# A quarter of each low part made on GpSimd, in the stage of the half-width experts

**Profile.** The page is one execution under the profiler, slowest core; times in us unless marked ns, Lnnn a source line. Parts: engine busy times, 40 slices in busy tenths (PEclk is TensorE's granted clock), DMA queues, the critical chain, the costliest instruction groups (busy, mean ns, idle before and its releaser), DMA issues.

```text
span 1787.6 us, 25825 instructions
## 1 busy us (share of the span) xinstructions
PE 1704.8 (95%) x9974; PEld 1374.2 (77%) x9974; DVE 1371.5 (77%) x1235; ACT 1090.9 (61%) x1082; POOL 50.5 (3%) x100
## 2 busy tenths in 40 slices
PE   5999999899999998988999999999999999999997
PEld 2999999699999785666677776777677766788785
DVE  5656667577677588579789878897988888887886
ACT  1444544543333455487777777786867768767774
POOL 0200000001010000000000000000000000000000
PEclk9999999999999999999999999999999999999999
DMA  9976655268788431279889989898999899999993
GB/s 348 325 242 217 212 190 191 94 216 298 262 298 288 142 119 48 71 284 394 310 289 388 337 317 366 326 372 309 381 336 383 297 355 379 382 346 341 361 352 132
DMA packets 245612, 504.89 MB, mean 282 GB/s; under 512 B 11360, under 2 KB 83200, under 8 KB 245504
## 3 DMA queue, kind: packets, MB, share of 16 engines
q1 hardware_dynamic: 230224, 458.26, 71.4%
q0 software_dynamic: 12032, 43.00, 6.6%
q10 hardware_dynamic: 3248, 2.17, 0.4%
HBM read 502.34 MB, written 1.05 MB: 282 GB/s over the span
## 4 chain that ended last, share of the span: by engine, by line
PE 72%; DVE 17%; issue 6%; ACT 4%; DMA 1%; ACTq 0%; DVEq 0%
PE ps L1327 18%; PE ps L1331 13%; DVE wlo L1535 10%; PE ps L968 9%; PE ps L972 9%; PE ps L975 9%; PE ps L1375 3%; ACT whi L587 2%; PE ps L1040 2%; PE ps L1305 2%; PE ps L1420 2%; PE ps L1023 1%; PE ps L1094 1%; PE ps L1118 1%; DMA xs<-x 1%
## 5 line engine op out<-in xcount | busy, mean ns | idle before, releaser
L1535 DVE TENSOR_TENSOR wlo<-raw,whi 128x2048 fp32r<-128x2048 f32 x428 | 967.3, 2287 | 251.2 <-ACT whi L587 250.5
L587 ACT ACTIVATE whi<-raw 128x2048 fp32r<-128x2048 f32 x428 | 807.4, 1911 | 195.2 <-PE ps L972 85.5
L1327 PE MATMUL ps<-whi,ahi 128*128 128x512 f32 x896 | 296.3, 407 | 1.6 <-issue 0.9
L1331 PE MATMUL ps<-wlo,ahi 128*64 128x512 f32 (+1 forms) x896 | 258.9, 396 | 20.2 <-DVE wlo L1535 20.0
L968 PE MATMUL ps<-ahi,whi 128*128 128x256 f32 x832 | 238.7, 287 | 1.7 <-DVE alo L1594 1.7
L972 PE MATMUL ps<-alo,whi 128*128 128x256 f32 x832 | 236.1, 284 | 0.0
L975 PE MATMUL ps<-ahi,wlo 128*128 128x256 f32 x832 | 236.0, 284 | 0.0
L1331 PEld LDWEIGHTS ps<-wlo,ahi 128*64 128x64 f32 (+1 forms) x896 | 136.3, 155 | 94.9 <-DVE wlo L1535 34.3
L1327 PEld LDWEIGHTS ps<-whi,ahi 128*128 128x128 f32 x896 | 164.9, 189 | 46.8 <-issue 10.8
L968 PEld LDWEIGHTS ps<-ahi,whi 128*128 128x128 f32 x832 | 159.8, 192 | 4.9 <-issue 3.5
L972 PEld LDWEIGHTS ps<-alo,whi 128*128 128x128 f32 x832 | 159.9, 192 | 0.3
(11 more groups left out here) (249 smaller groups left out, 2122.2 us busy)
## 6 DMA issues: line engine op xcount, KB each, us to landing
raw<-l_exp_w_gate SPq DMA_DIRECT2D x112, 1024.0 KB, 7.7
raw<-l_exp_w_up SPq DMA_DIRECT2D x112, 1024.0 KB, 8.4
raw<-l_exp_w_down SPq DMA_DIRECT2D x112, 1024.0 KB, 7.1
raw<-l_w_in SPq DMA_DIRECT2D x42, 1024.0 KB, 6.0
mraw<-mod_w POOLq DMA_DIRECT2D x80, 512.0 KB, 5.4
raw<-l_ffn_w_gate SPq DMA_DIRECT2D x14, 1024.0 KB, 5.1
raw<-l_ffn_w_up SPq DMA_DIRECT2D x14, 1024.0 KB, 6.5
raw<-l_ffn_w_down SPq DMA_DIRECT2D x14, 1024.0 KB, 5.8
```

The source lines that it names most:

```text
L587: act.activation(whi[s % SPL][:, :], raw[s % RAW][:, :], ACT.Copy).then_inc(hi_done, 1)
L1327: ins = pe.matmul(dst, stat, whi[s % SPL][:, a:a + BANK], start=start, stop=False, skip_group_check=True)
L1331: ins = pe.matmul(dst, stat, wlo[s % SPL][:, a:a + BANK], start=False, stop=stop, skip_group_check=True)
L1535: dve.tensor_tensor(wlo[s % SPL][:, :], raw[s % RAW][:, :], whi[s % SPL][:, :].bitcast(F32), ALU.subtract).then_inc(lo_done, 1)
```

**Timings so far.**

- median of 3 runs: 1787.22 us
- the profiled execution: 1789.28 us, span 1787.6 us, granted clock 0.986
- PE busy: 1704.8 us, 95%
- DVE busy: 1371.5 us, 77%
- ACT busy: 1090.9 us, 61%
- POOL busy: 50.5 us, 3%, all before 700 us
- HBM read: 502.34 MB, 282 GB/s over the span
- chain that ended last: PE 72%, DVE 17%, issue 6%, ACT 4%, DMA 1%

**Reference program.**

```python
def swiglu(h, w_gate, w_up, w_down):
    return (jax.nn.silu(h @ w_gate) * (h @ w_up)) @ w_down

def moe_swiglu(h, router_w, w_gate, w_up, w_down):
    """Top-2-of-8 experts; weights = softmax over the two selected logits (Mixtral)."""
    logits = (h @ router_w).astype(jnp.float32)
    top_val, top_idx = lax.top_k(logits, TOP_K)
    top_w = jax.nn.softmax(top_val, axis=-1)
    gates = jnp.sum(jax.nn.one_hot(top_idx, N_EXPERTS, dtype=jnp.float32) * top_w[..., None], axis=-2)
    y = jnp.zeros_like(h)
    for e in range(N_EXPERTS):          # w_gate[e], w_up[e]: (1024, 3584), w_down[e]: (3584, 1024)
        y = y + gates[..., e:e + 1] * swiglu(h, w_gate[e], w_up[e], w_down[e])
    return y
```

**Modification.** The tiles from number `M_MOE + 3` to the last one before the experts of 128 tokens, 247 of 428, are "shared": VectorE subtracts only columns 0 to 1535, and GpSimd subtracts columns 1536 to 2047 of the same tile with an instruction of its own and a counter of its own, `lo_pool`. Whoever waited for the low part now waits for both counters: TensorE before the products with it, ScalarE before it writes over the high part, and the fetch before it writes over the raw tile. GpSimd's loop stands behind its DMA issues.

```diff
+SHARED = M_MOE + SPL
+SHARED_END = tile_of(FIRST_M, 0)
+DVE_PART = 1536
+
+
+def shared(s):
+
+    return SHARED <= s < SHARED_END
...
             def fetch(s, rr, src, dims):
 
                 waits(sp, lo_done, s - RAW + 1 + 6 * rr)
+                if shared(s - RAW):
+                    sp.wait_ge(lo_pool, s - RAW - SHARED + 1)
...
             with pool.Fori(0, 6) as v:
                 fetch_vector(1, v)
+            for s in range(SHARED, SHARED_END):
+                pool.wait_ge(hi_done, s + 1)
+                pool.wait_ge(w_used, s - SPL + 1)
+                pool.tensor_tensor(wlo[s % SPL][:, DVE_PART:TILE], raw[s % RAW][:, DVE_PART:TILE],
+                                   whi[s % SPL][:, DVE_PART:TILE].bitcast(F32), ALU.subtract).then_inc(lo_pool, 1)
...
                 waits(act, lo_done, s - SPL + 1 + 6 * rr)
+                if shared(s - SPL):
+                    act.wait_ge(lo_pool, s - SPL - SHARED + 1)
...
             def ready(s, rr=0):
 
                 pe.wait_ge(lo_done, s + 1 + 6 * rr)
+                if shared(s):
+                    pe.wait_ge(lo_pool, s - SHARED + 1)
...
                 waits(dve, w_used, s - SPL + 1 + 6 * rr)
-                dve.tensor_tensor(wlo[s % SPL][:, :], raw[s % RAW][:, :], whi[s % SPL][:, :].bitcast(F32),
+                n = DVE_PART if shared(s) else TILE
+                dve.tensor_tensor(wlo[s % SPL][:, 0:n], raw[s % RAW][:, 0:n], whi[s % SPL][:, 0:n].bitcast(F32),
                                   ALU.subtract).then_inc(lo_done, 1)
```

More of the change, by code:

```diff
@@ L300, in build @@
         lo_done = sem("lo_done")
+        lo_pool = sem("lo_pool")
         hi_used = sem("hi_used")
```

**Estimate beforehand.** TensorE, 99 and 97% busy, was taken to bound the kernel. Low part 2.86 plus other work 0.34 gave 3.20 us a tile against 3.04, +39 us on 247 tiles, taken as +25: 1812 us, range 1764 to 1865.

**Effect.** The edit cost 5.2% of the run time.

The median of four runs went from 1787.37 to 1880.42 us (1877.16 to 1881.97), a ratio of 1.052 with a 95% interval of 1.0507 to 1.0533. The prediction had 1812 us and a range up to 1865 us: slower was right, the size was not.

The account below looks back on a forecast made before the run.

Parts of the forecast that it names:

- The passes in line: Low part of a shared tile: VectorE's 1.72 us and GpSimd's 1.14 us add to 2.86 us instead of 2.29.
- GpSimd's pass: GpSimd's 512 columns of a shared tile: assumed at half VectorE's pace, 1.14 us, as no row showed its arithmetic.
- VectorE's own part: VectorE's 1536 columns of a shared tile: cut to three quarters of 2.29 us, 1.72 us, on 247 tiles.
- taking a middle: Total over 247 shared tiles: the upper part of the middle, +25 us, was taken where the full sum gave +39.
- VectorE's other work: VectorE outside the low parts, 1000 to 1200 us: 22.1 us, or 0.34 us a tile.
- the discount: Shared tiles: +25 us instead of +39, since other work done beside GpSimd would still fit under TensorE's 3.04 us.
- the pace before: Kernel before, 1000 to 1200 us: 66 tiles in 200 us, 3.04 us a tile, bounded by TensorE.
- The other side: Shared tiles: GpSimd ends within VectorE's 1.72 us, TensorE loses low-part waits; some 20 us less, 1767 us; faster 0.29.

**Why slower was right and the size too small.**

**The main cause, shown.** GpSimd's subtraction of 512 columns and VectorE's of 1536, each with both inputs in SBUF (where `raw`, `whi` and `wlo` lie), ran one after the other, not side by side: they usually took 2.80 and 2.23 us, against 1.26 and 1.74 us at the shortest. Without any work on GpSimd, the last quarter of the low part left out, the kernel took 1763.1 us. With a subtraction of the same size on GpSimd, on buffers that nobody else touches and with a result that nobody waits for, it took 1871.7 us. So 108.6 us come from the hold-up alone; the change, with GpSimd doing the quarter itself, took 1880.4 us, 8.7 us more. The shorter VectorE pass gives back 24.3 us of this against the kernel before, 1787.4 us, and the net is +93.

**The passes in line, as the prediction added them up.** Its 2.86 us for a tile's low part are VectorE's pass and GpSimd's one after the other. No row of the kernel before shows that they take turns, since GpSimd does nothing there; the runs show it. The shortest and the usual length are 1.26 and 2.80 us on GpSimd for 512 columns, 1.74 and 2.23 us on VectorE for 1536. Taking turns did not need the same buffers: with separate buffers the durations were the same (1.26 and 2.80 us on GpSimd, a mean of 2.28 us on VectorE in both kernels). With GpSimd only writing zeros, for 1.49 us a tile and waited for by all, VectorE's pass stayed at 1.76 us and the kernel took 1765.9 us. So neither the hand-over nor GpSimd's writes held VectorE's subtraction up; that leaves GpSimd's subtraction. It differs from a fill by its reading and by its arithmetic, which were not tried apart.

**Term mis-sized: GpSimd's pass.** The prediction assumed half of VectorE's pace for it, 1.14 us for 512 columns, which no run shows; undisturbed it took 1.26 us. That alone is 0.12 us on 247 tiles, 30 us. A plain quarter takes the time to be in proportion to the columns, and it was not: 256 columns took 0.72 us and 512 took 1.26, so 0.54 us for the second 256, which leaves an estimate of 0.18 us (0.72 less 0.54) for no column at all. VectorE's own part in the prediction has the same fault, smaller: three quarters of 2.29 us are 1.72, and it took 1.76, which is 0.04 us on 247 tiles, 10 us.

**Step that failed: taking a middle.** Adding VectorE's part, GpSimd's and VectorE's other work (0.34 us a tile), the prediction got 3.20 us a tile against 3.04, +39 us. It then took +25, because the other work might hide beside GpSimd and what stays under TensorE's pace would cost little. Two thirds of that work did run beside GpSimd, as shown below, and the discount was still not there to take. Measured, the tiles went by at (1597.2 - 765.3) / 246 = 3.38 us (first and last start of GpSimd's passes) against 3.01 before (744 us for 247 tiles): 0.37 us a tile, 91 us in the stage. Of the 66 us between +25 and these 91, the discount is 14 us, GpSimd's pass 30, VectorE's part 10, the pace before (3.01 and not 3.04) 7, and some 5 are left between 3.36 and 3.38 us.

Worked out afterwards from the shortest passes measured, the same sum comes within 0.08 us of the pace in all runs in which GpSimd reads:

| run | VectorE + GpSimd + other, us | sum | pace of a tile |
|---|---|---|---|
| before | 2.29 + 0 + 0.34 | 2.63 | 3.01 |
| 256 columns on GpSimd | 2.02 + 0.72 + 0.34 | 3.08 | 3.11 |
| 512 on GpSimd, other buffers, not waited for | 1.76 + 1.26 + 0.34 | 3.36 | 3.34 |
| the change | 1.76 + 1.26 + 0.34 | 3.36 | 3.38 |
| all 2048 on VectorE, 512 more in the background | 2.29 + 1.26 + 0.34 | 3.89 | 3.81 |

The third and the last pace are (1593.4 - 770.7) / 246 and (1708.3 - 770.7) / 246. In the kernel before, where TensorE was busy 99 and 97% of the two windows, the sum of 2.63 us lies under the pace of 3.01 and doesn't show.

**What of the other work is held up.** Here are groups of the kernel before from 1000 to 1450 us:

```profile
L2092 DVE TENSOR_TENSOR hhb<-arena,hhb 128x256 fp32r<-128x256 f32 x25 | 10.5, 419 | 0.0
L2087 DVE TENSOR_TENSOR arena<-arena,ps 128x256 f32<-128x256 f32 x24 | 10.0, 416 | 1.9 <-ACT arena L884 1.9
...
L2017 DVE TENSOR_SCALAR arena<-cst,acc 128x128 f32<-128x128 f32 x4 | 1.2, 341 | 0.0
```

These are the same in the kernel after:

```profile
L2115 DVE TENSOR_TENSOR hhb<-arena,hhb 128x256 fp32r<-128x256 f32 x22 | 20.1, 914 | 0.0
...
L2110 DVE TENSOR_TENSOR arena<-arena,ps 128x256 f32<-128x256 f32 x22 | 9.1, 415 | 10.2 <-ACT arena L904 10.2
L2040 DVE TENSOR_SCALAR arena<-cst,acc 128x128 f32<-128x128 f32 x4 | 5.2, 1348 | 0.0
```

The subtraction with both inputs in SBUF went from 0.42 to 0.91 us, and the scaling by a scalar (`TENSOR_SCALAR`) from 0.34 to 1.35; the product with one input in PSUM (`ps`, where TensorE writes its results) stayed at 0.42. The one that VectorE started at 1107.09 us in the kernel after took 0.41 us inside GpSimd's pass from 1105.52 to 1108.33, and of all 41 from 770 to 1600 us none took over 0.423 us; those of 512 columns with an input in PSUM took 0.68 to 0.69 us before and after. In the kernel before, 57.5 us of VectorE's busy time from 770 to 1510 us went to instructions that read PSUM. That is 0.23 us a tile, two thirds of its other work, and such work did run beside GpSimd. So the close fit of the full sum is in part luck. It counts as taking turns what doesn't, and it leaves out the 0.10 to 0.15 us by which, as estimated above, passes that follow each other overlap: from 1114.07 to 1122.46 us VectorE made three low parts in strict turns with GpSimd and started one every 2.77 us, which is even under TensorE's 3.01. What brings the pace from there to 3.38 us are losses that the sum doesn't name, such as waits between the engines; how they split was not tried and stays open.

**The other side did not come about.** The faster case needed the passes side by side. Its price was right: with VectorE's part shortened and nothing on GpSimd the kernel took 1763.1 us, where 1767 was named.

**What to carry to other kernels.**

Before a part of a VectorE pass goes to GpSimd, measure whether the two passes run side by side. Two subtractions, each with both inputs in SBUF, did not here (usually 2.80 and 2.23 us, at the shortest 1.26 and 1.74): for such a pair add the two passes up instead of taking the longer one, and compare the sum with the pace of the engine that bounds the stage. A sum just above that pace was already a loss: with 256 columns on GpSimd, 3.08 us against 3.01, the kernel took 1812.9 us, some 26 us more than before. Here a quarter of the columns saved 0.53 us of VectorE and cost 1.26 us of both. Once the passes are taken to be in line, forecast with the full sum rather than with a discount that no row supports, and take the shortest of a form's durations as its price and the usual one as the sign of a hold-up.

**What the runs showed of the hardware that was not expected.**

- Small VectorE instructions were held up too, also with one input. A copy of 128x16 took 0.18 us in the kernel before and 1.02 us at 1137.33 us in the kernel after, ending at 1138.35, 0.03 us after a GpSimd pass (1137.04 to 1138.32); another, at 1138.59 us, started 0.09 us before GpSimd's next pass and took 0.18 us. A copy of a single column (128x1) at 1137.14 us took its usual 0.15 us inside that same GpSimd pass.
- Beside GpSimd's two fills of zeros a copy of 128x9 from SBUF went from 0.17 to 0.40 us and the 128x128 scaling by a scalar from 0.34 to 0.82 us, both in the mean, while the 1536-column subtraction stayed at 1.76 us.
- A reduction from SBUF, 128x12 from 128x108, took 0.27 us in the kernel before and the same in the kernel after, at 1441.16 us inside a GpSimd pass (1440.96 to 1442.27).
- A subtraction on GpSimd whose result nobody used still cost the kernel before 199 us (1986.1 against 1787.4), at 1.26 us of work on each of 247 tiles: an engine that nobody waited for was not free.
